# A kernel front with its queues in another order on every engine

**Profiler page.** The page is one execution under the profiler, slowest core; times in us unless marked ns, Lnnn a source line. Parts: engine busy times, 40 slices in busy tenths (PEclk is TensorE's granted clock), DMA queues, the critical chain, the costliest instruction groups (busy, mean ns, idle before and its releaser), DMA issues.

```text
span 369.1 us, 3581 instructions; the slowest of 8 cores (364.2 to 369.1 us)
## 1 busy us (share of the span) xinstructions
PE 299.0 (81%) x1341; PEld 204.1 (55%) x1341; DVE 198.4 (54%) x272; ACT 130.3 (35%) x204; POOL 134.1 (36%) x87
## 2 busy tenths in 40 slices
PE   0669999999449980814669999999999999999990
PEld 0147867888348430814668788754444444445680
DVE  1010000574912269998422674857488487699845
ACT  1021003747254592712411501444433533552221
POOL 0000000462700568190520220492655465679200
PEclk9999889988858886786786998999999999999997
DMA  7999999979907601091152033099402400000003
GB/s 180 323 334 334 343 331 329 337 246 301 325 2 199 229 4 52 0 285 57 59 167 119 0 100 129 20 334 344 157 0 61 169 0 0 0 2 0 1 2 114
DMA packets 12309, 55.26 MB, mean 150 GB/s; under 512 B 1115, under 2 KB 1539, under 8 KB 11140
## 3 DMA queue, kind: packets, MB, share of 16 engines
q1 hardware_dynamic: 11204, 50.83, 41.9%
q0 software_dynamic: 1088, 4.19, 3.6%
HBM read 53.97 MB, written 1.05 MB: 149 GB/s over the span
## 4 chain that ended last, share of the span: by engine, by line
PE 49%; DVE 20%; issue 14%; ACT 6%; POOL 4%; DMA 4%; SPq 1%; DVEq 0%; POOLq 0%; ACTq 0%
PE bank_pair L916 15%; PE bank_pair L1400 5%; PE bank_pair L1135 5%; DMA w_mod<-in_w_mod 4%; PE bank_pair L995 4%; DVE w_o_lo L1316 4%; PE bank_pair L1387 3%; PE bank_pair L82 3%; PE bank_pair L83 2%; PE bank_pair L84 2%; DVE prob_sum L1197 2%; ACT square L454 2%; PE bank_pair L1388 2%; DVE chunk_max L1142 2%; PE bank_pair L948 2%
## 5 line engine op out<-in xcount | busy, mean ns | idle before, releaser
L1142 DVE TENSOR_REDUCE chunk_max<-bank_pair 128x1 f32<-128x512 f32 (+1 forms) x80 | 49.0, 634 | 41.1 <-PE bank_pair L1135 40.8
L916 PE MATMUL bank_pair<-w_kvs,xt 128*128 128x256 f32 x256 | 64.8, 419 | 1.6 <-ACT w_kvs L484 1.6
L916 PEld LDWEIGHTS bank_pair<-w_kvs,xt 128*128 128x128 f32 x256 | 53.8, 212 | 11.9 <-DMA xt<-in_x_t 2.0
L1197 POOL TENSOR_TENSOR prob_sum<-prob_sum,prob 128x1024 f32<-128x1024 f32 x20 | 51.9, 2596 | 18.5 <-DVE prob_sum L1197 16.6
L1246 ACT ACTIVATE prob<-bank_pair 128x1024 f32<-128x1024 f32 x36 | 36.8, 1024 | 52.6 <-PE bank_pair L1388 52.5
L1400 PE MATMUL bank_pair<-prob,v 128*64 128x512 f32 x144 | 38.8, 618 | 0.0
L1135 PE MATMUL bank_pair<-keys,q_hilo 128*128 128x512 f32 (+1 forms) x80 | 35.6, 455 | 1.3 <-DVE chunk_max L1142 1.0
L403 POOL TENSOR_TENSOR w_lo<-w_raw,w_hi 128x1024 fp32r<-128x1024 f32 x8 | 18.9, 2374 | 36.7 <-ACT w_hi L520 36.7
L373 POOL TENSOR_SCALAR stat_eps<-stat 128x4 f32<-128x4 f32 x5 | 4.4, 880 | 74.0 <-ACT square L454 73.8
L1387 PE MATMUL bank_pair<-q_hilo,keys 128*128 128x512 f32 x72 | 30.7, 426 | 0.0
L1388 PE MATMUL bank_pair<-q_negm,keys 65*128 65x512 f32 x72 | 28.6, 397 | 0.0
(11 more groups left out here) (157 smaller groups left out, 500.2 us busy)
## 6 DMA issues: line engine op xcount, KB each, us to landing
xf<-in_x_fold SPq DMA_DIRECT2D x5, 2048.0 KB, 20.1
xt<-in_x_t SPq DMA_DIRECT2D x18, 512.0 KB, 16.2
w_mod<-in_w_mod SPq DMA_DIRECT2D x8, 1024.0 KB, 15.6
w_raw<-in_w_gates SPq DMA_DIRECT2D x8, 512.0 KB, 4.7
w_gate<-in_w_mod SPq DMA_DIRECT2D x8, 512.0 KB, 5.0
w_o_hi<-in_w_o POOLq DMA_DIRECT2D x4, 1024.0 KB, 15.8
w_o<-in_w_o SPq DMA_DIRECT2D x2, 2048.0 KB, 13.5
w_q<-in_w_query SPq DMA_DIRECT2D x1, 2048.0 KB, 15.9
```

The lines of the kernel that those rows point to most:

```text
L916: last = nc.tensor.matmul(kv_tile(g)[:, e, :], k.xt[i % XT_SLOTS][:, c, :], weights[:, c, :], start=(c == 0), stop=(c == KD - 1))
L1142: nc.vector.reduce_max(k.chunk_max[:, qt, kc:kc + 1], max_bank(k, b, u)[:, 0:MAX_CHUNKS[kc]], X_AXIS).then_inc(s.max_free, 1)
L1197: return tensor.tensor_tensor(k.prob_sum[:], before, k.prob[(b * PAIRS + n) % PROBS][:], ALU.add)
```

**Timings so far.**

| | us |
|---|---|
| time, two runs | 366.65 and 385.75, median 376.2 |
| the profiled execution, its own time | 371.06 |
| span of the slowest core in it (core 3) | 369.1 |
| spans of the eight cores | 364.2 to 369.1 |
| PE busy, of that span | 299.0 (81%) |
| DVE busy | 198.4 (54%) |
| ACT busy | 130.3 (35%) |
| POOL busy | 134.1 (36%) |
| DMA, 55.26 MB | mean 150 GB/s |

**Reference program.**

```python
def reference(x, c, ctx, c_ctx, norm_g, w_mod, b_mod, w_in, q_g, k_g, w_f, w_o, final_g):
    ...
        h = rmsnorm(x, norm_g[l]) * (1 + scale[:, None]) + shift[:, None]
        hc = rmsnorm(ctx, norm_g[l]) * (1 + scale_c) + shift_c
        ...
        k_ctx = rmsnorm(split_heads(pc_kv[..., :KV_W], N_KV_HEADS), k_g[l])
        v_ctx = split_heads(pc_kv[..., KV_W:], N_KV_HEADS)
        p = h @ w_in[l]
        q = apply_axial_rope(rmsnorm(split_heads(p[..., Q0:K0], N_Q_HEADS), q_g[l]), cos, sin)
        k = apply_axial_rope(rmsnorm(split_heads(p[..., K0:V0], N_KV_HEADS), k_g[l]), cos, sin)
        v = split_heads(p[..., V0:GA0], N_KV_HEADS)
        attn = blocked_gqa(q, jnp.concatenate([k, k_ctx], axis=1), jnp.concatenate([v, v_ctx], axis=1))
        x_new = x + gate[:, None] * gated_merge(p, attn, w_f[l], w_o[l])
        ...
    return rmsnorm(x, final_g)
```

**Change tried.** Every queue of the front gets another fixed order. In the loads, the rows of folds 0 and 1 come before the second half of the modulation weights, and the rest of the row loads are spread among the token tiles. The order of the key units becomes 0, 1, 2, context, 3. ScalarE takes the step (mean plus epsilon) of the token norms from GpSimd, and VectorE those of the heads; VectorE also squares the keys in ScalarE's place. Keys and queries are multiplied by the rotary tables before their rstd is ready, and one multiply by it then writes both copies, so that ScalarE's copy is gone. The gates and the Fourier rows are issued in four parts each, and the maxima of block 0 wait for one key unit and for one half of the queries instead of for all of them.

```diff
         def load_rows(at):
+            if at == 1:
+                sp.wait_ge(s.m, 2)
+            elif at >= ROW_SLOTS:
+                sp.wait_ge(s.acc, 4 * (at - ROW_SLOTS) + 2)
             sp.dma_start(k.xf[at % ROW_SLOTS][:], d["x_fold"][ROW_ORDER[at]]).then_inc(s.xf[at % ROW_SLOTS], 16)
...
+        load_mod(0)
+        load_mod(1)
+        load_mod(2)
+        load_xt(0)
+        load_small()
+        load_mod(3)
+        load_xt(1)
+        load_key_weights()
+        load_xt(2)
+        load_xt(3)
+        load_rows(0)
         load_xt(4)
         load_xt(5)
-        sp.wait_ge(s.mod_row, 1)
-        for j in range(4, 8):
-            load_mod(j, 0)
         load_xt(6)
+        load_rows(1)
         load_xt(7)
-        load_rows(0)
+        load_mod(4)
+        load_mod(5)
         load_xt(8)
         load_xt(9)
-        load_rope(0, ROPE_SPLIT, s.rope)
-        sp.wait_ge(s.m, 2)
-        load_rows(1)
+        load_mod(6)
+        load_mod(7)
         load_xt(10)
         load_xt(11)
+        load_rope()
         load_rows(2)
-        for i in range(12, KT):
-            load_xt(i)
-        load_rope(ROPE_SPLIT, KT, s.rope_late)
-        sp.dma_start(k.w_q[:], d["w_query"]).then_inc(s.w_q, 16)
-        sp.wait_ge(s.acc, 2)
+        load_xt(12)
+        load_xt(13)
         load_rows(3)
-        sp.wait_ge(s.x_tr, KD // 2)
+        load_xt(14)
+        load_xt(15)
+        load_rows(4)
+        load_xt(16)
+        load_xt(17)
         load_gate(0)
+        load_query_weights()
         load_gate(1)
-        sp.wait_ge(s.acc, 6)
-        load_rows(4)
-        sp.dma_start(k.coef[:], d["coef"]).then_inc(s.coef, 16)
-        sp.wait_ge(s.kv, NG)
+        load_fourier()
         load_gate(2)
-        sp.wait_ge(s.q_proj, OT)
         load_gate(3)
+        load_coef()
         load_gate(4)
-        sp.wait_ge(s.acc, 10)
-        sp.dma_start(k.w_f[:], d["w_fourier"]).then_inc(s.w_f, 16)
...
             at = ROW_ORDER.index(t)
-            pool.wait_ge(s.square, 4 * at + 4)
-            nc.gpsimd.tensor_scalar(k.stat_eps[:, t, :], k.stat[:, t, :], 1.0 / D, EPS, ALU.mult, ALU.add).then_inc(s.eps, 1)
             pool.wait_ge(s.eps, at + 1)
...
-            pool.wait_ge(s.hsum, v + 1)
-            nc.gpsimd.tensor_scalar(stat, stat, 1.0 / HD, EPS, ALU.mult, ALU.add).then_inc(s.hmean, 1)
             pool.wait_ge(s.hmean, v + 1)
...
+            if quarters[-1] == 3:
+                act.wait_ge(s.square, 4 * at + 4)
+                nc.scalar.activation(k.stat_eps[:, t, :], k.stat[:, t, :], ACT.Identity, scale=1.0 / D,
+                                     bias=k.eps_col).then_inc(s.eps, 1)
...
-        def key_double(t):
-            act.wait_ge(s.k_rot, KEY_ORDER.index(t) + 1)
-            rot = k.k_rot[:, 0:unit_tiles(t)]
-            nc.scalar.activation(rot[:, :, :, 1, :], rot[:, :, :, 0, :], ACT.Copy).then_inc(s.k_dup, 1)
...
+        squares(0)
+        squares(1)
+        fold_scale(0)
+        fold_scale(1)
         mod_copy(1)
-        squares(0, range(0, 2))
         mod_copy(2)
-        squares(0, range(2, 4))
-        act.wait_ge(s.bias, 1)
-        nc.scalar.activation(k.bias_bc[:].rearrange("p s n -> p (s n)"), bank[7], ACT.Copy).then_inc(s.bias_c, 1)
-        fold_scale(0)
-        key_squares(0)
-        squares(1)
-        key_double(0)
-        fold_scale(1)
-        key_squares(1)
+        channel_copy(0)
+        channel_copy(1)
+        bias_copy()
         context_weights()
+        squares(FT)
+        own_normed()
         key_high(0)
-        squares(FT)
-        key_double(1)
-        own_normed()
+        squares(2)
+        h_out(0)
+        fold_scale(2)
+        h_out(1)
         key_high(1)
-        for u in range(KD // 2):
-            h_out(u)
+        h_out(2)
+        h_out(3)
+        squares(3)
         h_high()
...
         def head_sums(t):
             v, n = KEY_ORDER.index(t), unit_tiles(t)
             stat = k.hstat[:, 0:n * HKV]
+            dve.wait_ge(s.evac, evacuated(t))
+            nc.vector.tensor_tensor(k.k_sq[:, 0:n, :], k.kv[:, 0:n, 0:KV_W], k.kv[:, 0:n, 0:KV_W], ALU.mult).then_inc(s.k_sq, 1)
             dve.wait_ge(s.k_sq, v + 1)
             if v:
                 dve.wait_ge(s.hrstd, v)
             nc.vector.reduce_sum(stat, k.k_sq[:, 0:n, :].rearrange("p e (h d) -> p (e h) d", h=HKV), X_AXIS).then_inc(s.hsum, 1)
-
-        def rotate(rot, normed, by_sin):
-
-            nc.vector.tensor_tensor(halves(rot, 0), halves(normed, 0), halves(by_sin, 1), ALU.subtract)
-            return nc.vector.tensor_tensor(halves(rot, 1), halves(normed, 1), halves(by_sin, 0), ALU.add)
+            dve.wait_ge(s.hsum, v + 1)
+            nc.vector.tensor_scalar(stat, stat, 1.0 / HD, EPS, ALU.mult, ALU.add).then_inc(s.hmean, 1)
+
+        def rotate(by_cos, by_sin, turned, at):
+
+            dve.wait_ge(turned, at + 2)
+            nc.vector.tensor_tensor(halves(by_cos, 0), halves(by_cos, 0), halves(by_sin, 1), ALU.subtract).then_inc(turned, 1)
+            nc.vector.tensor_tensor(halves(by_cos, 1), halves(by_cos, 1), halves(by_sin, 0), ALU.add).then_inc(turned, 1)
+            dve.wait_ge(turned, at + 4)
+
+        def key_turn(t):
+
+            v, n = KEY_ORDER.index(t), unit_tiles(t)
+            if t == FT:
+                at = 4 * v
+                keys = k.kv[:, 0:n, 0:KV_W].rearrange("p e (h d) -> p e h d", h=HKV)
+                gain = k.gain_rows[:, 1:2, :].unsqueeze(2).broadcast_to([P, n, HKV, HD])
+                nc.vector.tensor_tensor(k.k_cos[:, 0:n], keys, gain, ALU.mult).then_inc(s.k_cs, 1)
+                dve.wait_ge(s.k_cs, at + 1)
+                return
+            at = 4 * v - (3 if v > CTX_UNIT else 0)
+            keys = k.kv[:, :, 0:KV_W].rearrange("p e (h d) -> p e h d", h=HKV)
+            dve.wait_ge(s.rope_gain, 1 if 4 * t < ROPE_SPLIT else 2)
+            cos, sin = (k.rope[:, 4 * t:4 * t + 4, i, :].unsqueeze(2).broadcast_to([P, 4, HKV, HD]) for i in range(2))
+            nc.vector.tensor_tensor(k.k_sin[:], keys, sin, ALU.mult).then_inc(s.k_cs, 1)
+            nc.vector.tensor_tensor(k.k_cos[:], keys, cos, ALU.mult).then_inc(s.k_cs, 1)
+            rotate(*(b[:].rearrange("p e h d -> p (e h) d") for b in (k.k_cos, k.k_sin)), s.k_cs, at)
 
         def key_rotate(t):
             v, n = KEY_ORDER.index(t), unit_tiles(t)
+            key_turn(t)
             dve.wait_ge(s.hrstd, v + 1)
             if v:
                 dve.wait_ge(s.k_tr, v)
-                dve.wait_ge(s.k_rot, v)
-            rot = k.k_rot[:, 0:n].rearrange("p e h t d -> p (e h) t d")[:, :, 0, :]
-            keys = k.kv[:, 0:n, 0:KV_W].rearrange("p e (h d) -> p e h d", h=HKV)
-            rstd = k.hrstd[:, 0:n * HKV].rearrange("p (e h) -> p e h", h=HKV).unsqueeze(3).broadcast_to([P, n, HKV, HD])
-            nc.vector.tensor_tensor(k.k_n[:, 0:n], keys, rstd, ALU.mult).then_inc(s.k_n, 1)
-            dve.wait_ge(s.k_n, v + 1)
-            if t == FT:
-                nc.vector.tensor_tensor(rot, k.k_n[:, 0:n].rearrange("p e h d -> p (e h) d"),
-                                        k.gain_rows[:, 1:2, :].broadcast_to([P, n * HKV, HD]), ALU.mult).then_inc(s.k_rot, 1)
-                return
-            normed, by_sin = (b[:].rearrange("p e h d -> p (e h) d") for b in (k.k_n, k.k_sin))
-            dve.wait_ge(s.rope_gain, 1 if 4 * t < ROPE_SPLIT else 2)
-            cos, sin = (k.rope[:, 4 * t:4 * t + 4, i, :].unsqueeze(2).broadcast_to([P, 4, HKV, HD]) for i in range(2))
-            nc.vector.tensor_tensor(k.k_sin[:], k.k_n[:], sin, ALU.mult).then_inc(s.k_cs, 1)
-            dve.wait_ge(s.k_cs, 2 * t + 1)
-            nc.vector.tensor_tensor(k.k_n[:], k.k_n[:], cos, ALU.mult).then_inc(s.k_cs, 1)
-            dve.wait_ge(s.k_cs, 2 * t + 2)
-            rotate(rot, normed, by_sin).then_inc(s.k_rot, 1)
+            rot = k.k_rot[:, 0:n].rearrange("p e h t d -> p (e h) t d")
+            turned = k.k_cos[:, 0:n].rearrange("p e h d -> p (e h) d").unsqueeze(2).broadcast_to([P, n * HKV, 2, HD])
+            rstd = k.hrstd[:, 0:n * HKV].unsqueeze(2).unsqueeze(3).broadcast_to([P, n * HKV, 2, HD])
+            nc.vector.tensor_tensor(rot, turned, rstd, ALU.mult).then_inc(s.k_rot, 1)
...
+        scale_query_gain()
+        fold_pairs(0)
+        fold_add(0)
+        fold_pairs(1)
+        fold_add(1)
+        shift_columns()
         evacuate(0)
-        fold_pairs(0)
         head_sums(0)
-        fold_add(0)
         key_rotate(0)
         evacuate(1)
-        fold_pairs(1)
         head_sums(1)
+        key_rotate(1)
         key_low(0)
-        fold_add(1)
-        key_rotate(1)
+        evacuate(2)
+        fold_pairs(2)
+        head_sums(2)
+        fold_add(2)
+        key_rotate(2)
         key_low(1)
-        own_low()
         evacuate(FT)
         head_sums(FT)
         key_rotate(FT)
-        evacuate(2)
+        own_low()
+        evacuate(3)
+        key_low(2)
+        head_sums(3)
+        fold_pairs(3)
         query_sums(0)
-        head_sums(2)
```

(284 more changed lines are left out.)

247 lines of the change are left out of this document (137 added, 110 removed).

**Estimate beforehand.** Loads and TensorE bound the first 88 us, then TensorE's waits beside a crowded VectorE. 20 us of idle time and 4 of clock won, 3 lost at the start: net 21 off about 369, so 348 us, range 331 to 363.

**After the run.** New time over old: 0.902, so faster.

The changed kernel takes 333.9 us (median of 13 runs, 332.5 to 334.7) against 370.9 us for the kernel before, run beside it (median of 10). The ratio is 0.902, with a 95% interval of 0.898 to 0.906: about 37 us less, or 9.8%.

What follows compares the result with a forecast made beforehand.

Steps and rivals of the forecast that it cites:

- TensorE's idle time from 100 us to the last fold: TensorE, 100 to 122 and 140 to 180 us: about two thirds of 30.6 us idle won back, 20 us.
- faster clock: TensorE's 31.4 us of late work at 0.73 of its clock would be 23 at full clock; about 4 us won.
- later start: Start of the kernel: 0.96 MB loaded ahead of the last modulation weights at 335 GB/s, about 3 us lost.
- What bounds the front: Loads and TensorE hold it through 88 us; then TensorE waits while late-loaded folds and key units pile up on VectorE.
- The sum stopped at 180 us: Idle time was counted on TensorE from 100 to 122 and 140 to 180 us only, 30.6 of 62 us.
- Removed copies and hops to GpSimd: Front: ScalarE's copies removed and several hops to GpSimd avoided, named among the means of winning idle time; no own size.
- Gates and row maxima between the last keys: TensorE gets gates and maxima to do while the last keys are turned; no size of its own.
- Folds 0 and 1 in VectorE's empty stretch: Folds 0 and 1 done where VectorE is almost empty, 1.82 us busy from 20 to 50 us; no own gain given.
- The case against: One late row load or maximum holds a whole list and idle time only moves behind 180 us: 374 us.

**Why the direction was right and the gain larger.**

The main cause of the 37 us is the order of the engines' lists, and not the operations that were removed or moved. VectorE's idle time from 88 us to the end of the last fold (the last of the five additions of raw rows for the Fourier transform) fell from 28.3 to 7.5 us. With it the last fold, on which all gate outputs wait, moved from 173.9 to 148.1 us. Tests are told by the median span of the cores with an undisturbed clock, which is 364.1 us for the kernel before and 328.8 us for the changed one. With the old means, rotary multiplies and copies put back in the new order, the kernel took 327.7 us, 36.4 us less than the kernel before.

Parts of the gain were found one by one. Key unit 2 (the third 512 tokens) put back behind the context unit cost the changed kernel 9.5 us, and moved ahead of it gave the kernel before 8.5 us. Folds 0 and 1 put back among the key units cost 9.0 us. One entry of ScalarE's list made sooner gave the kernel before 6.8 us. Even if these add up, which no run shows, about 12 of the 37 us are not assigned to a place in the lists.

The forecast was 348 us with a range from 331 to 363, a gain of 21 us; the time is 333.9 us, a gain of 37 us, near the lower end of the range. Every term of its sum was too small, and one was missing. Measured on TensorE in the two profiles, from the start to the first exponential of attention on the slowest cores, the 37.3 us are:

| term of the forecast | forecast, us | measured, us |
|---|---|---|
| TensorE's idle time from 100 us to the last fold | 20 won | 25.6 won (30.4 to 4.8) |
| idle time behind the last fold | not in the sum | 7.6 won (8.65 to 1.03) |
| faster clock | 4 won | 8.3 won (TensorE busy 179.4 to 171.1) |
| later start, to 100 us | 3 lost | 4.2 lost (idle 18.9 to 23.1) |

- What bounds the front. The forecast read three waits of TensorE, of 7.9, 11.5 and 10.3 us, beside a crowded VectorE and concluded that the folds and key units had met in one pile behind late loads. The pile was right. Its root was only half right: the load of the rows of fold 2 was issued at 83 us and landed 19.4 us later, at about 102 us, but ScalarE left them until 125 us, as their squares stood behind the context unit in its list. With unit 2 alone moved ahead in the kernel before, cores took 355.6 us instead of 364.1.
- Two thirds of TensorE's idle time won back, a guess by share. This is the first term that was mis-sized: 25.6 of 30.4 us came back, as VectorE, on which TensorE waited, was left idle for only 7.5 us.
- The sum stopped at 180 us. The stretch behind it was put at nothing without a reason and gave 7.6 us of idle time. One entry of ScalarE's list was enough to gain there: with the high part of gate weights 5 made two entries sooner, the kernel before fell by 6.8 us, of idle time and clock together.
- The clock. The forecast took 31.4 us of slow work, from 100 to 122 and from 140 to 180 us, as the base. But TensorE also ran at 0.67 from 180 to 200 us, and the whole front has 179 us of work. The level can be read from the gate matmuls of the kernel before: up to 186.3 us one started every 0.21 us, and from 186.5 us every 0.12 us, the half clock (1.2 GHz) and the full one (2.4 GHz), after TensorE had been fed again since 180.6 us. The Trainium skill ("TensorE: Matmul & The Clock Gate", section "What's actually happening") says that the default state is the throttled one and that activity releases it. By that rule idle time is paid for twice, and the rows agree in direction: 29 us less idle time came with 8.3 us less busy time in the front for the same work (1341 matmuls in either profile, some 880 of them in the front), and behind 100 us the granted clock rose from 0.71 to 0.85 by stretch to 0.91 to 0.94. How much of the 8.3 us is due to the idle time alone is not shown, as executions of one kernel differ too: the kernel before had 0.92 to 0.95 of the clock from 50 to 100 us in its profile and 0.95 to 0.99 in that of a test with the same work up to there.
- The later start, 3 us for loads put ahead of modulation weights. It was right in kind and a little small: TensorE's waits for these weights rose from 9.3 to 14.8 us, and its idle time up to 100 us from 18.9 to 23.1 us.
- Removed copies and hops to GpSimd. They were named among the causes and are at most a small one: putting them back left the time within about 1 us, at a clock of 0.97 to 0.98 against 0.93 to 0.96. At like clocks they and the early maxima differ by 4.5 us together from a kernel with the new operations and late maxima, so a few us may be theirs. VectorE pays for what the others are spared: its multiply that writes both copies of a unit takes 1.23 us, while the copy took ScalarE 0.63 us.
- Gates and row maxima between the last keys, to keep TensorE fed. The first five maxima bring nothing: with them late again, cores took 323.2 us against 328.8. That the gates fill TensorE is how the changed trace looks (24.87 of 29.70 us busy up to the last fold); no run took them away.
- Folds 0 and 1 in VectorE's empty stretch. They went to 50 to 70 us (11.61 us of work there) and not to 20 to 50 us. Putting them back cost 9.0 us, because the row slots stayed taken and the load queue stood still for 30 us: the query projection started at 131.0 instead of 118.4 us, and from there to the last fold it took no longer.
- The case against, idle time that only moves behind 180 us, did not come about: behind the last fold it fell from 8.65 to 1.03 us. Its 374 us do not follow from the base of 369 us either, to which a later start of 3 us adds up to 372.

**What to carry to other kernels.**

Where engines run fixed lists tied by semaphores, ask of every long idle stretch of the engine that is crowded later: what was the next entry waiting for, and what stood ahead of that on the engine that makes it. One key unit whose squaring stood some 20 us too late in ScalarE's list cost more here (8.5 us) than the removed copies and hops can have (4.5 us at most, if early maxima do not help). Put buffers that are reused by loads on the same inspection: an entry that frees a slot late stops every load behind it, 30 us long in the test with the late folds. When a gain is forecast, cut the whole way to the next fixed stage into stretches by milestones, and give each one an idle and a clock term.

**What was not expected of the hardware.**

The same small operation took very different times on GpSimd and on VectorE. In the kernel before, GpSimd's step from a sum to a mean plus epsilon, and VectorE's multiply by a rotary table, each at its short and its long duration:

```profile
133.24 0.20 POOL L407 TENSOR_SCALAR qstat<-qstat 128x8 f32<-128x8 f32 x1 [2.15 <-DVE qstat L752]
...
157.14 2.27 POOL L391 TENSOR_SCALAR hstat<-hstat 128x8 f32<-128x8 f32 x1
```

```profile
138.79 0.69 DVE L765 TENSOR_TENSOR q_n<-q_n,rope 128x512 f32<-128x512 f32 x1
...
144.45 2.86 DVE L728 TENSOR_TENSOR k_n<-k_n,rope 128x512 f32<-128x512 f32 x1
```

At 133.24 us VectorE was idle, and at 157.14 us it was scaling rows for a fold (2.46 us from 156.89 us). At 144.45 us GpSimd was subtracting weights (2.33 us from 144.43 us), and at 138.79 us it was taking a small power of 128x8 elements (2.08 us from 138.17 us). The Trainium skill ("GPSIMD Engine Reference", section "Key points") says that the two engines share their SBUF interfaces and contend when a VectorE instruction has two SBUF inputs. The two slow rows agree with it. The multiply at 138.79 us had two SBUF inputs and GpSimd's power beside it and was not slowed, so these rows alone do not give the condition. No run here took the neighbour away, and spans on GpSimd are rough.
